# Two of the expert weight loads of each layer issued in halves, and the gate/up units laid out by chunk

### What is the reference?

```python
def cross_attention(h, m, wq, wk, wv, wo):
    ...
    o = jnp.einsum('bhqk,bkhd->bqhd', p, v).reshape(B_, S_, D_MODEL)
    return o @ wo

def hier_moe(h, wg, bg, we, be, w_gate, w_up, w_down):
    ...
    for e in range(N_EXPERTS):
        hid = jax.nn.silu(t @ w_gate[e]) * (t @ w_up[e])
        y = y + combine[:, e:e + 1] * (hid @ w_down[e]).astype(jnp.float32)
    return y.reshape(B_, S_, D).astype(h.dtype)

for l in range(DEPTH):
    ...
    h = h + cross_attention(rms_norm(h, norm_cross[l]), rms_norm(mem, norm_mem[l]),
                            xa_wq[l], xa_wk[l], xa_wv[l], xa_wo[l])
    h = h + hier_moe(rms_norm(h, norm_ffn[l]), router_group_w[l], router_group_b[l],
                     router_expert_w[l], router_expert_b[l],
                     expert_w_gate[l], expert_w_up[l], expert_w_down[l])
```

### What does the change do?

The last of `xout1`'s matmuls that reads its first four chunks, and the last of unit 0's matmuls that reads its first chunk, each raise a new semaphore `half_free`. Behind `half_free` SyncE loads the first half (128 x 2048) of the unit that takes the slot; behind `unit_free`, as before, the second half. PE waits for both halves before it uses the unit. So that a gate/up unit's first half is what its first chunk needs, all gate/up units now lie as (c w e f), in HBM and in the view that the matmuls read. Besides, the semaphore `mem_step` and the unused `rounds` of the later rounds are dropped; `mem_rstd` takes over the count of the first.

```diff
+HALVED_BEHIND = ("xout1", 0)
+
+def halved(n):
+    before = RING_ORDER[n - RING][1] if RING <= n < len(RING_ORDER) else None
+    return HALVED_BEHIND.index(before) if before in HALVED_BEHIND else None
...
+        half_free = sem("half_free")
+        half_in = [sem(f"half_in{n}") for n in range(len(HALVED_BEHIND))]
...
+                if halved(n) is not None:
+                    sp.wait_ge(half_free, len(HALVED_BEHIND) * of + halved(n) + 1)
+                    dst, src = expert_unit(lay, name, ring[slot])
+                    sp.dma_start(dst[:, 0:UNIT // 2], src[:, 0:UNIT // 2]).then_inc(half_in[halved(n)], 16)
+                    sp.wait_ge(unit_free, base + (n + 1))
+                    sp.dma_start(dst[:, UNIT // 2:UNIT], src[:, UNIT // 2:UNIT]).then_inc(unit_in[slot], 16)
+                    return
                 sp.wait_ge(unit_free, base + (n + 1))
...
                     mm = pe.matmul(o[:, :], lhs[:, c, t * P:t * P + P], w[:, c], start=(c == 0), stop=(c == KC - 1))
+                    if prefix == "xout" and t == T - 1 and n == 1 and c == KC // 2 - 1:
+                        mm.then_inc(half_free, 1)
...
                 if buffer is None:
+                    if halved(n) is not None:
+                        pe.wait_ge(half_in[halved(n)], LOADED * (lay + 1))
                     wait_number(base, n)
...
-            def up(E, q, base, units, free_before, part=range(4)):
+            def up(E, q, base, units, free_before, part=range(4), first=False):
...
-                    w = unit_memory(base, number, buffer, loads).rearrange("p (w e c f) -> p e w c f", e=QUAD, w=2, c=2)
+                    w = unit_memory(base, number, buffer, loads).rearrange("p (c w e f) -> p e w c f", e=QUAD, w=2, c=2)
...
+                        if first and n == 0 and c == 0:
+                            mm.then_inc(half_free, 1)
...
-                    up(E, q, base, units_of(q, 0, 4), freed(units_of(q - 1, 5, 6)[0][1]) if q and q != DRAIN else None)
+                    up(E, q, base, units_of(q, 0, 4), freed(units_of(q - 1, 5, 6)[0][1]) if q and q != DRAIN else None, first=q == 0)
...
-        x = a[name].reshape(L, nq, QUAD, 4, 2, P, FE).transpose(0, 1, 3, 5, 2, 4, 6).reshape(L, nq, 4, P, QUAD, 2 * FE)
-        out.reshape(L, nq, UNITS_PER_QUAD, P, 2, QUAD, 2 * FE)[:, :, 0:4, :, k] = x
+        x = a[name].reshape(L, nq, QUAD, 4, 2, P, FE).transpose(0, 1, 3, 5, 4, 2, 6)
+        out.reshape(L, nq, UNITS_PER_QUAD, P, 2, 2, QUAD, FE)[:, :, 0:4, :, :, k] = x
```

More of the change, by code:

```diff
@@ L407, in hybrid_trunk @@
         EXPERTS = [{n: sem(f"{n}{lay}") for n in of_experts} for lay in range(L)]
-        LATER_ROUNDS = [{n: sem(f"later_{n}{lay}") for n in of_experts + ["places_moved"]} for lay in range(L)]
+        LATER_ROUNDS = [{n: sem(f"later_{n}{lay}") for n in of_experts[1:] + ["places_moved"]} for lay in range(L)]
         h_moved = sem("h_moved")
@@ L427, in hybrid_trunk @@
         mem_meansq = sem("mem_meansq")
-        mem_step = sem("mem_step")
         mem_rstd = sem("mem_rstd")
@@ L1356, in _ @@
             act.wait_ge(mem_meansq, 1)
-            act.activation(nt[:, :], ms[:, :], ACT.Ln).then_inc(mem_step, 1)
-            act.wait_ge(mem_step, 1)
+            act.activation(nt[:, :], ms[:, :], ACT.Ln).then_inc(mem_rstd, 1)
+            act.wait_ge(mem_rstd, 1)
             act.activation(rs0[:, :], nt[:, :], ACT.Exp, scale=-0.5).then_inc(mem_rstd, 1)
@@ L1687, in _ @@
             dve.tensor_scalar(ms[:, :], ss[:, 0:T], 1.0 / D, EPS, ALU.mult, ALU.add).then_inc(mem_meansq, 1)
-            dve.wait_ge(mem_rstd, 1)
+            dve.wait_ge(mem_rstd, 2)
             dve.tensor_tensor(nt[:, :], rs0[:, :], rs0[:, :], ALU.mult).then_inc(setup_done, 1)
```

### Where does the old version spend its time?

The page is one execution under the profiler, slowest core; times in us unless marked ns, Lnnn a source line. Parts: engine busy times, 40 slices in busy tenths (PEclk is TensorE's granted clock), DMA queues, the critical chain, the costliest instruction groups (busy, mean ns, idle before and its releaser), DMA issues.

```text
span 912.4 us, 12045 instructions
## 1 busy us (share of the span) xinstructions
PE 848.4 (93%) x5156; PEld 562.7 (62%) x5156; DVE 287.1 (31%) x589; ACT 171.0 (19%) x395; POOL 15.0 (2%) x21
## 2 busy tenths in 40 slices
PE   7999999999999999879889999999999999777785
PEld 6888876679665466525536887766975644332431
DVE  2327576132244111001103666713123511110101
ACT  2211135312131000000012212441121200000003
POOL 0600000000000000000000000000000000000000
PEclk9999999999999999999999999999999999988999
DMA  9944355174649999999998344408564999999994
GB/s 355 387 185 144 145 185 185 47 317 152 273 173 396 428 425 427 425 428 424 428 424 338 146 160 185 185 1 325 253 275 185 369 430 425 428 428 424 427 429 189
DMA packets 23927, 272.67 MB, mean 299 GB/s; under 512 B 3008, under 2 KB 3392, under 8 KB 5952
## 3 DMA queue, kind: packets, MB, share of 16 engines
q1 hardware_dynamic: 22576, 270.50, 72.6%
q10 hardware_dynamic: 1296, 1.37, 0.5%
HBM read 270.81 MB, written 1.05 MB: 298 GB/s over the span
## 4 chain that ended last, share of the span: by engine, by line
PE 77%; DMA 15%; DVE 3%; ACT 2%; another core or an unknown queue 1%; issue 1%; PEld 1%; SPq 1%; DVEq 0%; PEldq 0%; ACTq 0%
PE bank L625 17%; PE bank L706 11%; PE bank L753 9%; DMA ring<-in_expert_units 9%; PE bank L1065 6%; DMA early<-in_expert_units 5%; PE bank L787 5%; PE bank L799 4%; PE bank L732 4%; PE bank L692 3%; PE bank L684 2%; PE bank L1095 2%; PE bank L1076 2%; PE bank L883 2%; PE bank L646 1%; PE bank L837 1%
## 5 line engine op out<-in xcount | busy, mean ns | idle before, releaser
L625 PE MATMUL bank<-uT,ring 128*128 128x256 f32 x480 | 107.0, 381 | 0.8 <-DVE uT L1634 0.8
L625 PEld LDWEIGHTS bank<-uT,ring 128*128 128x128 f32 x480 | 90.3, 190 | 14.1 <-DVE uT L1634 1.0
L753 PE MATMUL bank<-ring,xT 128*32 128x512 f32 x544 | 67.3, 633 | 20.2 <-DMA ring<-in_expert_units 20.1
L753 PE MATMUL bank<-early,xT 128*32 128x512 f32 x480 | 58.2, 623 | 15.9 <-DMA early<-in_expert_units 15.9
L799 PE MATMUL bank<-yy,states 128*128 128x512 f32 x128 | 63.3, 623 | 2.9 <-ACT yy L1537 1.4
L2098 DVE TENSOR_TENSOR hid<-hid,bank 128x256 f32<-128x256 f32 x16 | 6.7, 422 | 167.0 <-ACT hid L1527 167.0
L1065 PEld LDWEIGHTS bank<-uT,ring 128*128 128x128 f32 x512 | 57.8, 192 | 1.1 <-DVE uT L1634 0.5
L1065 PE MATMUL bank<-uT,ring 128*128 128x128 f32 x512 | 57.8, 275 | 0.0
L753 PEld LDWEIGHTS bank<-ring,xT 128*32 128x32 f32 x544 | 17.1, 113 | 65.4 <-issue 46.3
L706 PE MATMUL bank<-ring,early 128*128 128x512 f32 x128 | 56.6, 592 | 0.0
L706 PE MATMUL bank<-ring,uT 128*128 128x512 f32 x128 | 55.9, 592 | 0.0
(11 more groups left out here) (313 smaller groups left out, 1024.4 us busy)
## 6 DMA issues: line engine op xcount, KB each, us to landing
ring<-in_expert_units SPq DMA_DIRECT2D x52, 2048.0 KB, 26.7
early<-in_expert_units SPq DMA_DIRECT2D x42, 2048.0 KB, 28.7
ring<-in_fixed_units SPq DMA_DIRECT2D x16, 2048.0 KB, 8.5
ring<-in_fixed_units SPq DMA_DIRECT2D x24, 1024.0 KB, 16.3
early<-in_expert_units SPq DMA_DIRECT2D x4, 1024.0 KB, 10.0
ring<-in_fixed_units SPq DMA_DIRECT2D x4, 512.0 KB, 4.3
ring<-in_fixed_units SPq DMA_DIRECT2D x2, 768.0 KB, 4.1
early<-in_mem_turned SPq DMA_DIRECT2D x2, 512.0 KB, 5.4
```

The lines of the kernel that those rows point to most:

```text
L625: mm = pe.matmul(o[row0:row0 + m], w[:, c, c0:c0 + m], rhs[:, c], start=(c == 0), stop=(c == chunks - 1))
L753: mm = pe.matmul(bank[2][32 * e:32 * e + 32, :], xT[:, 2 * n + c, 32 * e:32 * e + 32], w[:, e, :, c], start=(n == 0 and c == 0), stop=(n = ...
```

### What were the times without the change?

| | before |
|---|---|
| time, median of 3 | 914.68 us |
| time of the profiled execution | 914.23 us |
| span of the profiled execution | 912.4 us |
| PE busy | 848.4 us (93%) |
| PE weight load busy | 562.7 us (62%) |
| DVE busy | 287.1 us (31%) |
| ACT busy | 171.0 us (19%) |
| moved by DMA | 272.67 MB, mean 299 GB/s |
| mean granted TensorE clock | 0.985 |
| PE waiting for expert units (ring, early), gate/up matmuls | 20.1 + 15.9 us |
| chain that ended last | PE 77%, DMA 15%, DVE 3%, ACT 2% |

### Faster or slower?

The kernel needs nearly the same time, 0.23% less.

| | time, us (median) | runs | ratio to before | 95% interval |
|---|---|---|---|---|
| before | 914.58 | 12 | | |
| after | 912.24 (911.39 to 913.79) | 12 | 0.9977 | 0.9968 to 0.9985 |

The change saves 0.23%, about 2.1 us. The profiled executions show little of it: span 912.4 us before, 912.0 us after, times 914.23 and 913.79 us. Executions of one kernel lie 2 to 3 us apart, so two single profiles don't size a gain of 2 us; they show where it arises.

The account below looks back on a forecast made before the run. The prediction took the experts to be bound by the weight stream, whose start sets the end. From 914.7 us it took 1.8 us, giving 912.9, with perhaps a tenth more: 912.8 us, range 911.2 to 914.4.

Parts of the forecast that it names:

- the experts are bound by the weight stream: Each layer's experts, from some 80 us behind their start: DMA engines full at 427 GB/s from 300 us on.
- its beginning sets the end: Start of the experts' stream, the load of unit 6 issued at 281.66 us: an earlier issue reaches the end whole.
- The size: Unit 0's slot halved: unit 6's first half issued 0.9 us earlier in each layer, 1.8 us in all.
- layout and dropped semaphores are worth 0: Gate/up matmuls in the new layout: runs of 256 columns stay, so matmuls of the same length, 0.
- The danger named: New stride or halves slow gate/up matmuls or stream by 1%: 3.6 us per layer, 916.5 us; slower had chance 0.06.
- the half in the slot of the output projection counts 0: xout1's slot halved: 1 MB moves into idle DMA, saving 2.5 us of queue only ahead of unit 6; counted 0.
- The step that missed: Halving xout1's slot was counted 0, leaving the whole 1.8 us to halving unit 0's slot.
- the dry queue ahead of the stream: Just before unit 6 DMA falls to a share of 0.61: the queue has run dry and the stream waits.

### Why was the prediction right, but for one step?

The main cause of the measured 0.9977 is that the load of the first unit that the experts' unbroken weight stream begins with is issued 0.85 us earlier in each of the two layers, behind half of the gate/up unit whose slot it takes. It shows in what DMA had moved in the 43 us up to 20 us behind PE's first gate/up matmul: 13.4 MB before and 13.8 MB after in both layers, 0.8 to 1.0 us of a stream of 427 GB/s. It shows at the end of layer 0's last wait for a unit, 183.68 us behind PE's first gate/up matmul before and 182.92 us behind it after; with nothing halved but that one load, in an execution whose stream ran smoothly, it was 183.03 us. And it shows in the opposite test: holding that load 1.7 us in the kernel before cost 2.9 us (1.9 to 3.9), about 1.5 us in each layer.

- That the experts are bound by the weight stream and that its beginning sets the end was right. The DMA engines ran at 427 GB/s before and 428 after, and PE's waits for units fell from 36.0 to 32.9 us.
- The size, 0.9 us in each layer and 1.8 us in all (912.9 us), was right: measured were 2.1 us (1.4 to 2.9) and, timed again, 0.9980 (0.9972 to 0.9989), which is 1.8 us.
- That layout and dropped semaphores are worth 0 was right: without any halves the kernel took 1.0000 of before (0.9992 to 1.0009). The danger named, a gate/up matmul or a stream 1% slower, did not come: the four units of quad 0 took 7.07 us in both layouts.
- That the half in the slot of the output projection counts 0 was right for that half alone: 1.0002 (0.9992 to 1.0011). The step that missed is that it counts 0 beside the other one as well, so that the half at the gate/up slot would bring the whole gain by itself. With the halves at the gate/up slot alone the kernel took 0.9995 (0.9987 to 1.0004) on one chip and 0.9988 (0.9978 to 0.9998) on another, that is 0.5 and 1.1 us of gain instead of 1.8. With the projection slot's unit loaded whole but 1.3 us earlier it took 0.9980 (0.9971 to 0.9989). I had read the dry queue ahead of the stream as proof that work taken out of it is worth nothing. But it runs dry only between 281 and 282 us, while the new half is issued at 281.05 us: without the megabyte taken ahead the new load meets a queue that still drains.
- How the missing part is lost then shows in two of eight profiled layers of kernels that halve the gate/up slot but load the projection slot's unit no earlier: the stream gets to 377 to 401 GB/s and falls to 246 to 303 for 2 us, with the engines mostly busy, and the lead of 0.4 MB is gone; in the one of the two where it can be read, layer 0's last wait then ends 183.61 us behind PE's first gate/up matmul, as late as in the kernel before. In none of six profiled layers of kernels that load that unit earlier, so that the queue is empty or nearly so, did that happen. That the queue's state is the cause, and what slows the packets, is not shown. On an empty queue the new half's first bytes come only 0.9 us behind its issue; by then the old queue has nearly drained, so the two loads hardly overlap, which leaves open why that should cost anything. How much of the gain hangs on the second half load stays open as well: 0.7 us by the medians of the one comparison on one chip, whose intervals overlap, and up to 1.6 us across chips.

### What carries over to other kernels?

Where a stage is bound by an unbroken stream of loads, look for its first load; in this kernel what that load waited for set the end. Freeing half a buffer there, 0.85 us sooner, was worth 0.9 to 1.0 us in each of the two layers, and holding the load 1.7 us cost about 1.5 us in each; the 1 MB taken ahead of the stream brought nothing by itself. Look at the queue in the microseconds ahead of that first load too, and at more than one profile of the stream's start: two of eight such starts lost their whole lead within 8 us. Test such a gain in the other direction with a larger dose, since the delay moved the time by more than the gain did.

### What did the runs show of the hardware?

- On an empty queue the stream needs about 3 us to come up. Windows of 1 us of after, layer 0, from 279.92 us on:

```profile
280.92:281.92 1.00, 1.00 (x16) 0.27 (x10) 0.86 (x6) 0.00 (x0) 0.00 (x0) 1.00 0.00 0
281.92:282.92 1.00, 1.00 (x12) 0.26 (x8) 0.93 (x4) 0.00 (x0) 0.00 (x0) 1.00 1.04 164
282.92:283.92 1.00, 1.00 (x16) 0.37 (x12) 0.32 (x1) 0.00 (x0) 0.00 (x0) 1.00 0.88 352
283.92:284.92 1.00, 1.00 (x16) 0.28 (x11) 0.00 (x0) 0.00 (x0) 0.00 (x0) 1.00 1.04 442
```

  The instruction that issues the half stands from 281.05 to 281.38 us; no byte is recorded up to 281.92 us, then come 164, 352 and 442 GB/s. The first bytes in finer windows:

```profile
281.38:281.98 0.60, 0.60 (x12) 0.13 (x4) 0.53 (x4) 0.00 (x0) 0.00 (x0) 1.00 0.00 0
281.98:282.08 0.10, 0.10 (x4) 0.00 (x0) 0.10 (x1) 0.00 (x0) 0.00 (x0) 1.00 3.05 492
```

  They come 0.93 us behind the start of the issuing instruction and 0.60 us behind its end. The Trainium skill's page "DMA: Bandwidth & Descriptors", section "Specifications", has about 0.6 us to the first byte for loads issued by SyncE; counted from the end of the instruction, the trace agrees.
- The granted clock after one and the same wait differs between executions: PE idled for 2.14 us at the end of layer 0's last wait for a unit in one profile of the changed kernel and for 2.10 us in the other, and the next unit's matmuls took 3.55 us at 0.50 and 1.92 us at 1.00. About 1.0 us of that reaches PE's next work, which in the faster executions waits 0.60 us more: half the gain of this change.
